# One fp32 block pair on one core: the even mixer's query blocks regrouped, and the norm at the end of the first block joined with the first norm of the second

## What was changed

The even mixer's queries are taken as 16 meta queries and two blocks of 128 (`QB2`). A unit is now a pair of heads (`pair_unit`, which the odd mixer had as `window_unit` and now shares; its own diff is left out): one wide bank per head, 144 and 272 keys side by side. The index scores are one unit for both blocks; their matmuls alternate between the two halves of the rows. The meta queries, which may see only the 16 meta keys, need no index scores and are done for all heads at once (`meta_unit`). Retention is a pair of heads as well, with rings of four for the decay tables, values and gates. The first three tiles of the mixer's output projection are computed slab by slab.

Between the blocks, `h` is no longer scaled first. The first feed-forward network is fed `h` times the product of both gains as each chunk of the sum is made, two sums of squares are collected (of `h`, and of gain times `h`), and both inverse roots are combined and applied where that network's projections leave PSUM. `h` itself is scaled between its tiles. Every feed-forward network now starts with two tiles ahead of the first flush of pending steps. The core of the diff:

```diff
@@ -45,6 +45,10 @@
 SLAB = 1024
 
 KB2 = [(0, 128), (128, 128), (256, 16)]
+QB2 = [(META, P), (META + P, P)]
+VB = QB2 + [(0, META)]
+PARTS = [(0, 0, META + P), (1, META + P, TOK)]
+BOTH = META + P + TOK
...
@@ -367,6 +378,8 @@
 
         def weight_tiles(src, k, c0, n, count, order, cut):
 
+            if k > 8:
+                return weight_tiles_by_slab(src, k, c0, n, count)
             held = []
             for _ in range(count):
...
+        def weight_tiles_by_slab(src, k, c0, n, count):
+            held = [psum.take() for _ in range(count)]
+            out = []
+            for k0 in range(0, k, 8):
+                kn = min(8, k - k0)
+                for b, o, free in held:
+                    i, wh, wl, there = slab(kn * P)
+                    mark = add("mm", o=o[:, 0:n], wh=wh, wl=wl, cols=range(kn), there=there, free=flat(free), first=k0 == 0,
+                               last=k0 + kn == k, chunks=[src.at(k0 + j, c0, n) for j in range(kn)], done=sig("slab")).done
+                    slab_done(i, mark)
+                    if k0 + kn == k:
+                        out.append((b, o, mark))
+            src.free = [mark]
...
+        class JointNorm(Norm):
+
+
+
+            def __init__(self, inner, gain):
+                super().__init__(0, TOK)
+                self.inner, self.gain = inner, gain
+                self.q, self.total, self.qfree = sumsq.take()
+                self.added = None
+
...
+                squares.free[s] = [st.added]
+
+            def finish(self):
+                inner = self.inner
+                (b1, o1, free1), (b, o, free) = psum.take(), psum.take()
+                (inner.r, inner.rs, rfree), (self.r, self.rs, rfree2) = rstd.take(), rstd.take()
+                st = add("norm_twice", o1=o1[:, 0:SEQ], o=o[:, 0:TOK], total1=inner.total[:, 0:SEQ], total2=self.total[:, :],
+                         added1=inner.added, added2=flat(self.added, self.meta_total), rs=inner.rs[:, :], rs2=self.rs[:, :],
...
+                         summed1=sig("summed"), summed=sig("summed"), ln1=sig("ln"), first=sig("rstd"), once=sig("twice_once"),
+                         squared=sig("twice_twice"), ln2=sig("ln"), second=sig("rstd"), done=sig("twice"))
+                sumsq.free[inner.q], sumsq.free[self.q] = [st.summed], [st.summed]
+                psum.free[b1], psum.free[b] = [st.ln1], [st.once]
+                inner.mark, self.mark = st.first, st.done
+
         def feed(k, gain, dst, c0, n, ready, src=None, urgent=False):
...
@@ -484,7 +557,12 @@
                 settle()
                 if norm is not None:
                     norm.square(h[:, m, norm.c0:norm.c0 + norm.n], h_ready[m])
-            if feeds is not None:
+                if joint is not None:
+                    joint.square(m, h[:, m, norm.c0:norm.c0 + norm.n], h_ready[m])
+                    h_read[m] = [("fed", counts["fed"]), ("square", counts["square"])]
+            if joint is not None:
+                later.append(joint.finish)
+            elif feeds is not None:
                 later.append(lambda: finish(norm, column))
 
...
+        def pair_unit(query, key, bias, bias_ready, value, ready, v_ready, dst, then, sinks=None):
+
+            while not (probs.open(2) and psum.open(2) and stats.open(2)):
+                yield True
+            held, heads = [probs.take() for _ in range(2)], []
+            for p0, (_, p, pfree) in zip((0, 64), held):
+                heads.append(([{"q": query(p0, QB2[qb][0]), "k": key(p0, nk), "c0": c0, "n": nk, "bias": bias(qb, nk),
+                                "bias_ready": flat(bias_ready)} for qb, c0, nk in PARTS], p, pfree))
+            slots, st = head_scores(heads, P, 64 ** -0.5, ready, sinks)
+            yield True
+            weighed = head_weigh(slots, st)
+            yield True
+            while not (v_ready and psum.open(3) and probs_t.open(3)):
+                yield True
+            at = META + P
+            turned = [head_turn(weighed[h], [(p, META, P, 0), (p, at + META, P, P), (p, at + META + P, P, SEQ)], [(P, 0, 3 * P)])
+                      for h, (_, p, _) in enumerate(held)]
+            turned.append(head_turn(weighed, [(p, c0, META, h * SEQ + qb * P) for h, (_, p, _) in enumerate(held)
+                                              for qb, c0, _ in PARTS], [(META, 0, 2 * SEQ)]))
+            for pi, _, _ in held:
+                probs.free[pi] = [turned[2][2].turned]
+            yield True
+            meta_t, mixes = turned[2][1], []
+            for h in range(2):
+                pt = turned[h][1]
+                mixes.append(([(value(h, 0, P), pt, P, 0, 0, SEQ), (value(h, 1, P), pt, P, SEQ, P, P),
+                               (value(h, 2, META), meta_t, META, h * SEQ, 0, SEQ)], h * 64, 64))
+            mx = head_mix(mixes, SEQ, [v_ready] + [t[2].done for t in turned], dst)
+            for t in turned:
...
@@ -1003,36 +1116,39 @@
                 if l == 0:
                     add_to_h(x, 4, C0, N, norm=norm, feeds=("attn1", other), column=QB, together=together)
                 else:
-                    add_to_h(x, 4, C0, N, norm=norm, together=together)
+                    joint = JointNorm(norm, "final")
+                    f1 = COLUMNS["f1g0"]
+                    gain = cols[:, f1:f1 + KC].rearrange("p (c t) -> p c t", t=1).to_broadcast([P, KC, META])
+                    meta_done = joint.meta(h[:, :, 0:META], meta_y[:, :, :], gain, other, meta_sq[:, :, :], [meta_loaded])
+                    add_to_h(x, 4, C0, N, norm=norm, feeds=(joint_gain, other), together=together, joint=joint)
+                    for k in range(KC):
+                        other.ready[k].append(meta_done)
                 x, other = other, x
-
-            norm.finish(D)
-            for k in range(KC):
-                h_ready[k] = add("final", h=h[:, k, C0:TOK], gain=col("final", k), rs=norm.rs[:, 0:N],
-                                 ready=flat(norm.mark, h_ready[k]), done=sig("h")).done
-            rstd.free[norm.r] = [h_ready[KC - 1]]
-
-
-
-        norm = Norm(0, TOK)
-        for k in range(KC):
...
+        def final_norm(k, norm=norm):
+            st = add("final", h=h[:, k, META:TOK], gain=col("final", k), rs=norm.rs[:, META:TOK],
+                     ready=flat(norm.mark, h_ready[k], h_read[k]), done=sig("h"))
...
                 gated = Ring([sb(f"{tag}_gated{i}", [P, TOK], F32, s2) for i in range(3)])
                 a = Split(sb(tag + "_hi", [P, FT, TOK], FR, s2), sb(tag + "_lo", [P, FT, TOK], FR, s2), FT)
+                between, ahead = list(between), []
+                for _ in range(2):
+                    ahead.append(weight_tile(x, KC, c0, n))
                 for j in range(FT):
-                    b, o, mark = weight_tile(x, KC, c0, n)
+                    b, o, mark = ahead.pop(0) if j == 0 else weight_tile(x, KC, c0, n)
                     flush()
                     g, gt, free = gated.take()
                     gm = norm.scale(gt[:, 0:n], o[:, 0:n], [mark, free])
                     psum.free[b] = [gm]
                     gm = add("silu", g=gt[:, 0:n], ready=gm, done=sig("silu")).done
-                    b, o, mark = weight_tile(x, KC, c0, n)
+                    b, o, mark = ahead.pop(0) if j == 0 else weight_tile(x, KC, c0, n)
                     s, y, free = whole.take()
                     ym = norm.scale(y[:, 0:n], o[:, 0:n], [mark, free])
...
+                        between.pop(0)()
                 add("table")
-                add_to_h(a, FT, c0, n, 0.5, following, feeds, column=KB2 if tag == "ffn10" else None)
+                add_to_h(a, FT, c0, n, 0.5, following, feeds, column=QB2 if tag == "ffn10" else None)
 
         def even_mixer(x, y_in, norm, following, feeds):
...
-                a_tiles += [value_tile(norm, av, r_av, t * P) for t in range(4)]
-                bias_ready = [None] * 3
-                heads = {}
...
-                def index_unit(qb):
-                    (q0, nq), nk = KB2[qb], width[qb]
...
+                def index_unit():
+                    adm, m = table("adm"), None
+                    for t in range(4):
+                        while not (psum.open(2) and probs.open(2)):
                             yield True
-                        b, o, free = psum.take()
-                        pi, p, pfree = probs.take()
-                        st = add("index", q=iq[p0:p0 + 64, t, q0:q0 + nq], k=ik[p0:p0 + 64, 0:nk], o=o[0:nq, 0:nk],
-                                 p=p[0:nq, 0:nk], left=left, base=left if hd else adm, weight=iw[0:nq, qb, hd:hd + 1],
-                                 ready=flat(r_i), free=flat(free), pfree=flat(pfree), sums=flat(m, r_iw, tm),
...
+                                 scored=sig("index_scored"), relu=[sig("index_relu") for _ in range(2)],
+                                 done=[sig("index_sum", 2) for _ in range(2)])
+                        m = st.done[1]
+                        for i in range(2):
```

(93 more changed lines are left out.)

374 lines of the change are left out of this document (250 added, 124 removed).

## What the kernel has to compute

```python
# end of the first block, start of the second
h = h + memory_cross_attention(rms_norm(h, xattn_norm_g[l]), ...)
...
x = rms_norm(h, final_norm_g)
h = concatenate([meta_tokens, x])                 # 16 + 256 rows
h = h + 0.5 * swiglu(rms_norm_2(h, ffn1_norm[0]), ffn1_w_in[0], ffn1_w_out[0])
...
# even mixer (second block, layer 0)
def even_mixer(h, w_in, a_qn, a_kn, w_out, top_k):            # top_k = 64
    aq, ak, av, iq, ik, iw, bq, bk, bv, bg = split_cols(h @ w_in, EVEN_SIZES)
    aq, ak = rms_norm_2(heads(aq), a_qn), rms_norm_2(heads(ak), a_kn)    # 8 heads of 64
    ya = dsa_attention(aq, ak, heads(av), heads(iq), ik, iw, top_k)
    yb = retention(pad_left(bq), pad_left(bk), pad_left(bv))[:, META_PAD:]
    yb = rms_norm_2(yb) * silu(bg)
    return concatenate([ya, yb]) @ w_out                     # 1536 -> 1024
# dsa_attention, per query q: score[s] = sum_h iw[h] * relu(iq[h] . ik[s]) over the keys s
#   of chunks up to the query's own; keep the 64 best keys; softmax attention over these
# chunk(t) = (t + 48) // 64: the meta tokens are chunk 0 and see only themselves
```

## Where the time went without the edit

| | before |
|---|---|
| median of 3 runs | 1714.0 us (1713.59 to 1715.75) |
| profiled execution: its time, its span | 1717.61 us, 1715.5 us |
| PE (matmul) busy | 1616.0 us (94%) |
| DVE (VectorE) busy | 1018.8 us (59%) |
| ACT (ScalarE) busy | 845.8 us (49%) |
| POOL (GpSimd) busy | 404.4 us (24%) |
| granted TensorE clock, mean | 0.967 |
| DMA queue of the weights | 243.08 MB, 43.7% of 16 engines |

### One profiled run, no edit

How to read it: one execution, slowest core, us unless ns; L and a number is a source line. 1 busy time by engine, 2 the same in 40 slices (tenths; PEclk the granted TensorE clock), 3 DMA queues, 4 the chain that set the end, 5 groups by cost and what they waited for, 6 DMA issues and landing times. The chain is left out here.

```text
span 1715.5 us, 30118 instructions
## 1 busy us (share of the span) xinstructions
PE 1616.0 (94%) x11863; PEld 1507.1 (88%) x11863; DVE 1018.8 (59%) x1883; ACT 845.8 (49%) x1622; POOL 404.4 (24%) x396
## 2 busy tenths in 40 slices
PE   5799999999996999999699999999999999899999
PEld 5688888888886999997588799999999998699999
DVE  6666756766745555546844546555555555766653
ACT  4556646547545444434354545444444445554442
POOL 2541314431504221111112232221222111132210
PEclk9999999999997999999799989999999999999999
DMA  6333435333324555543223235555555565245564
GB/s 211 99 112 105 142 117 154 123 99 118 129 87 134 174 172 172 179 153 104 67 88 103 84 125 182 177 172 174 168 176 173 166 181 170 74 160 183 187 186 134
DMA packets 73948, 245.00 MB, mean 143 GB/s; under 512 B 9168, under 2 KB 12496, under 8 KB 73808
## 3 DMA queue, kind: packets, MB, share of 16 engines
q1 hardware_dynamic: 73808, 243.08, 43.7%
HBM read 242.00 MB, written 1.05 MB: 142 GB/s over the span
## 5 line engine op out<-in xcount | busy, mean ns | idle before, releaser
L1321 PE MATMUL bank<-xa_hi,w_hi 128*128 128x272 f32 (+1 forms) x2136 | 631.2, 295 | 23.9 <-DVE w_lo L1574 14.5
L1323 PE MATMUL bank<-xa_hi,w_lo 128*128 128x272 f32 (+1 forms) x2136 | 619.9, 290 | 0.0
L1322 PE MATMUL bank<-xa_lo,w_hi 128*128 128x272 f32 (+1 forms) x2136 | 619.5, 290 | 0.0
L1574 DVE TENSOR_TENSOR w_lo<-w_raw,w_hi 128x1024 fp32r<-128x1024 f32 (+2 forms) x472 | 575.1, 1222 | 72.0 <-ACT w_hi L1446 71.0
L1446 ACT ACTIVATE w_hi<-w_raw 128x1024 fp32r<-128x1024 f32 (+2 forms) x472 | 471.4, 1003 | 129.3 <-PE bank L1323 114.4
L1321 PEld LDWEIGHTS bank<-xa_hi,w_hi 128*128 128x128 f32 x2136 | 411.4, 193 | 42.8 <-issue 19.4
L1322 PEld LDWEIGHTS bank<-xa_lo,w_hi 128*128 128x128 f32 x2136 | 411.0, 192 | 0.5
L1323 PEld LDWEIGHTS bank<-xa_hi,w_lo 128*128 128x128 f32 x2136 | 411.0, 192 | 0.0
L1321 PE MATMUL bank<-ffn_hi,w_hi 128*128 128x272 f32 (+1 forms) x704 | 201.7, 287 | 0.0
L1322 PE MATMUL bank<-ffn_lo,w_hi 128*128 128x272 f32 (+1 forms) x704 | 201.3, 286 | 0.0
L1323 PE MATMUL bank<-ffn_hi,w_lo 128*128 128x272 f32 (+1 forms) x704 | 200.9, 285 | 0.0
(11 more groups left out here) (289 smaller groups left out, 2224.5 us busy)
## 6 DMA issues: line engine op xcount, KB each, us to landing
w_raw<-in_ffn_in SPq DMA_DIRECT2D x176, 512.0 KB, 3.3
w_raw<-in_ffn_out SPq DMA_DIRECT2D x64, 512.0 KB, 3.5
w_raw<-in_w_in SPq DMA_DIRECT2D x48, 512.0 KB, 3.3
w_raw<-in_ev_in SPq DMA_DIRECT2D x41, 512.0 KB, 3.3
w_raw<-in_ffn_out SPq DMA_DIRECT2D x32, 384.0 KB, 4.1
w_raw<-in_w_out SPq DMA_DIRECT2D x16, 512.0 KB, 3.3
w_raw<-in_od_in SPq DMA_DIRECT2D x10, 512.0 KB, 3.3
w_raw<-in_w_xk SPq DMA_DIRECT2D x8, 512.0 KB, 3.2
```

Of the source, the lines that this page charges most:

```text
L1321: eng.matmul(o, w_h, a_h, start=first, stop=False)
L1322: eng.matmul(o, w_h, a_l, start=False, stop=False)
L1323: return eng.matmul(o, w_l, a_h, start=False, stop=last)
L1574: eng.tensor_tensor(st.dst, st.src, st.hi.bitcast(F32), ALU.subtract).then_inc(S["lo"], 1)
```

## Measured

Faster: a run takes 2.2% less time than it did.

| | before | after |
|---|---|---|
| median | 1714.88 us (4 runs, 1713.59 to 1718.57) | 1677.90 us (4 runs, 1677.59 to 1681.62) |
| ratio | | 0.9781, 95% interval 0.9765 to 0.9797 |
| span of the profiled execution | 1715.5 us | 1675.7 us |
| PE busy | 1616.0 us, x11863 | 1581.5 us, x11741 |
| DVE busy | 1018.8 us, x1883 | 1005.2 us, x1811 |

What follows compares the result with a forecast made beforehand. The prediction took TensorE to bound the kernel almost everywhere, so only its work, idle time and clock count. Its terms, 11 + 9 + 10 + 3 = 33 us, gave 1681 us, range 1664 to 1699.

Steps and rivals of the forecast that it cites:

- The passage between the blocks: Between the blocks, 520 to 540 us: feeding chunks while the sum is made, with two tiles covering the norm, saves 11 us.
- The mixer's TensorE work: Even mixer: dropping the 16-row block saves about 7 us, fewer, wider matmuls perhaps 5, less 3 for meta queries: 9 us.
- The mixer's idle time and half clock: Even mixer, 820 to 840 and 980 to 1000 us: 20.4 us lost to idle and clock; half, 10 us, comes back.
- The two tiles ahead elsewhere: In the other feed-forward networks, starting with two tiles ahead may give 3 us.
- The output projection that starts on early slabs: Even mixer: it can start on slabs not needing the last heads; a reason within the 10 us of idle and clock.
- The way to a slower kernel: Mixer: pairs hold two banks and buffers, await both top-k; half clock costs some 40 us, about 1722 us; slower: chance 0.05.

## Review

### Why the prediction was right, and where its reasons were not

The forecast was 1681 us, in a range of 1664 to 1699; the time is 1677.9 us. It came out right with two of its four terms wrong, and their errors of opposite sign were in part luck.

- **The passage between the blocks was put at 11 us.** It is 8 to 10 us. With the norms worked out apart again the kernel took 1688.5 us, 10 us more by the ratio, and the mixer began 7.9 us later in the trace. The mechanism was as told: TensorE had 8.37 us of matmuls between 520 and 540 us at about half clock, and has 17.31 us of them after. The longest wait that remains is one of 3.97 us for a weight slab that is split late, behind the feeds and squares.
- **The mixer's TensorE work was to fall by 9 us.** It fell by 36 us (busy time times clock: 250.05 times 0.91 before, 215.13 times 0.89 after). The 9 us were 7 for the 16-row scores, 5 for the value products and index weights, less 3 for the meta queries. The 16-row scores held 10.0 us. Regrouping the sparse attention's value products, 128 matmuls made 48, took 8.9 us (20.06 to 11.20, read in the run that issues the heads in turn). The pairing was not in the sum at all: matmuls of two heads, on different halves of the array, run at the same time, which took 5.4 us more off these value products, 4.1 off the retention scores, 5.4 off the sparse scores and 1.5 off the index scores, about 16 us (the last two are the line's busy time before, less 5.0 us for its 16-row group, against after). The index scores gain so little because neighbouring units had run side by side before.
- **The mixer's idle time and half clock were to give back 10 us.** They gave nothing: together they rose from 42.6 to 49.4 us. The 5.7 us wait for a key tile went, but the retention pairs brought a longer one: their value products waited for the decayed scores for 12.9 us in four places, 2.2 us before, and the clock was low in and behind these waits (0.77 from 785 to 800 us, 0.67 from 897 to 912 us). These two errors had opposite signs, 27 us of unseen work against 17 us of slack that came instead of going, and the sum still missed the mixer's 29.2 us by 10 us (19 us were forecast).
- **The two tiles ahead elsewhere were to give 3 us.** Outside the passage and the mixer 2.7 us went (1.1 us before the mixer, 1.6 us behind it). No run undid them alone.
- **The output projection that starts on early slabs** was named as a help. Computed by tiles again, it left the time where it was (1676.6 us).
- **The way to a slower kernel** (pairs hold two buffers and starve TensorE) did not come: TensorE did starve more in the mixer, 25.8 us instead of 20.1, and at a clock of 0.89 instead of 0.91, and the work fell by more.

The main cause of the 37 us is the even mixer, 29.2 us shorter in the traces; the joined norm is the second, with 8 to 10 us. Within the mixer the largest part that the runs isolate is its lighter load. Read from the kernel that issues the heads in turn (1671.0 us, 6 us faster than the changed kernel), 19 us of matmul work put back cost 13 us (1687.3 us); the 17 us of VectorE operations and the wider waits of before, on top of that, cost about 9 us more, to 1694.2 us, though each alone cost nothing that its ratio showed. So the lighter load is worth about 22 us, and the alternating order, which came with the pairs, costs 6 us of it. Matmul work does not turn into time one for one here, because the mixer also has slack: with the 19 us of work more TensorE idled for 13.0 us instead of 21.5, and the mixer grew by 14.3 us.

About 10 us of the mixer stay without a run of their own: it was 260.1 us long with all that was put back, and 270.1 us before (265.1 us in a second trace of nearly the same kernel). By the ratio the kernel with all of it back is 22 us faster than before, and the joined norm holds 8 to 10 us of these. The two traces suggest the schedule of the units. Windows, all engines, of the stretch in which the top-k rounds run, before and then after:

```profile
810.00:830.00 20.00, 10.38 (x64) 9.41 (x62) 17.24 (x57) 6.04 (x12) 1.52 (x2) 0.79 0.23 79
830.00:850.00 20.00, 17.55 (x98) 14.92 (x99) 16.72 (x50) 4.87 (x14) 3.27 (x3) 0.79 0.17 54
```

```profile
770.00:790.00 20.00, 15.42 (x124) 14.57 (x122) 17.36 (x59) 8.82 (x17) 1.54 (x2) 0.99 0.45 154
```

Before, three chains of top-k rounds ran from 804.8 to 843.1 us, into each other and into the first sparse scores (830.2 us), VectorE was busy for 33.96 of 40 us, and TensorE lost 12 us idle there and more to the clock. After, one chain is over by 787 us, ahead of the sparse scores at 803.5 us and later. VectorE is as busy while it lasts (17.36 of 20 us) and TensorE idles as much per time (4.58 of 20 us), but the stretch is half as long and at full clock. The waits for the projected tiles are not what sets it: narrowed in the old kernel, they moved to other tiles and the time stayed (1715.2 us). That the merged top-k is what the last 10 us hang on is argued from these rows, not shown; staggering it again in the new kernel was not tried.

### What to carry to other kernels

Before pricing a change of tiling, see whether it puts small matmuls on different halves of the array side by side, and whether they ran so already. The busy time of a group by shape hides the second: 16 matmuls here were busy for 5.8 us as a group, though most of them shared that time with a group of another shape. The busy time of the whole line (11.20 to 4.68 us) shows both. Then count the slack around them, idle time and half clock together: work that is removed from a stage with slack comes back only in part (13 of 19 us here), when two changes of opposite sign sit in one run a third run must part them, and two errors can cancel in such a sum, so check the terms and not only the total. A wait that a trace shows behind a busy engine moves on when it alone is taken away.

### What was not expected of the hardware

Making TensorE finish sooner made the kernel slower. With the retention scores and value products of two heads issued in turn and not alternating, those groups were busy twice as long (2.9 to 5.7 us, 2.6 to 5.2 us), yet the kernel was 6 us faster than the changed one (ratios 0.9747 and 0.9781, intervals apart by little). The mean granted clock in the mixer was 0.95 instead of 0.89 of 2.4 GHz, and over the whole span 0.980 instead of 0.966. It holds beyond the two traces: in all twelve runs of the three kernels with the heads in turn (two of these kernels have more work) the clock over the span is 0.972 to 0.980, and in the twenty runs of the changed kernel and its four variants with alternating heads and the joined norm it is 0.963 to 0.972.

In sum TensorE was busy for the same time, 215.13 and 214.64 us of the mixer, so the lower clock took back what the overlap saved. The rest is the idle time, 25.8 and 21.5 us, and with it the wait of the retention's value products for the decayed scores, 12.9 and 7.7 us. Behind two of these waits the clock was 0.77 and 0.67 in the changed kernel, and 1.00 at the same places with the heads in turn, where the waits were 2.61 and 1.49 us instead of 3.49 and 3.64. So the rows tie the lower level of 1.2 GHz to the longer waits. Whether the overlapped matmuls lower the clock by themselves is not shown; no run kept the waits and changed the overlap alone.
